# The second layer's modulation products move from the dense attention to the first layer's projection stage

### What does this kernel compute?

```python
def modulation(cond, w_mod, b_mod):
    m = jax.nn.silu(cond) @ w_mod + b_mod          # 1024 -> 6 * 1024, for c and for c_ctx
    return jnp.split(m[:, None, :], 6, axis=-1)

for layer in range(2):
    mod_c = modulation(c_ctx[None, :], w_mod[layer], b_mod[layer])
    mod_s = modulation(c, w_mod[layer], b_mod[layer])
    hc, hs = adaln(xc, mod_c[0], mod_c[1]), adaln(xs, mod_s[0], mod_s[1])
    # layer 0: projection to q, k, v, u_b, v_b; dense attention over latent and context keys, and a gating MLP
    # layer 1: projection to q, k, v; windowed attention
    xc = xc + mod_c[2] * out_c
    xs = xs + mod_s[2] * out_s
    xc = xc + mod_c[5] * conv_ffn(adaln(xc, mod_c[3], mod_c[4]), ...)
    xs = xs + mod_s[5] * conv_ffn(adaln(xs, mod_s[3], mod_s[4]), ...)
```

### What was edited?

The 12 products of layer 1 join the eight of layer 0 behind the projection blocks. They stand four each beside the second to the sixth block, at a rate of 0.36 where it was 0.2 for two each. The filler of the dense attention holds only the output projection and the MLP; its rate is worked out from a total of 262 where it was 298; the first load for layer 1 is no longer issued at the end of the projection stage, and the MLP no longer waits for the last product.

```diff
-        mods = mod_gen(ml[0][4:], "pair10", 3) if L == 0 else None
+        mods = mod_gen(ml[0][4:] + ml[1], "pair10", 3) if L == 0 else None
...
             if g is not None:
                 pr = merge(pr, g, 0.22 if L == 0 else 0.25)
-            if mods is not None and 1 <= i <= 4:
-                pr = merge(pr, take(mods, 2), 0.2)
+            if mods is not None and i >= 1:
+                pr = merge(pr, take(mods, 4), 0.36)
...
         o.need(lds["outP"][0], 1)
-        if L == 0:
-            o.need(ml[1][0], 1)
         o.add("bar", n=o.num("bar"))
...
             w = wout(P, 2, lds["outP"], f"w2{L}", 1, f"b2{L}", 1)
-            if L == 0:
-                w = merge(w, mod_gen(ml[1], f"w2{L}", 1), 1.2)
             yield from w
             first = (("d_wo", o.count["wo"] - 1), ("d_ad", (o.count["ad"] - 1, "tm", 7)), ("p_wo", o.count["wo"] - 1))
-            if L == 0:
-                first += (("d_mod", (23, 1)),)
...
         nslot = 320 if L == 0 else 224
-        total = 262.0 + (36 if L == 0 else 0)
+        total = 262.0
         run(merge(attention(S, f"sc2{L}", 2, f"acc2{L}", 1, 4, 2, LAGS[L]), filler(), 0.96 * total / nslot))
```

### Where does the old version spend its time?

How to read it: one execution, slowest core, us unless ns; L and a number is a source line. 1 busy time by engine, 2 the same in 40 slices (tenths; PEclk the granted TensorE clock), 3 DMA queues, 4 the chain that set the end, 5 groups by cost and what they waited for, 6 DMA issues and landing times.

```text
span 3124.7 us, 47698 instructions; the slowest of 8 cores (3106.4 to 3124.7 us)
## 1 busy us (share of the span) xinstructions
PE 2609.2 (84%) x14688; PEld 1392.7 (45%) x14850; DVE 1709.1 (55%) x2793; ACT 1698.5 (54%) x2340; POOL 832.4 (27%) x855
## 2 busy tenths in 40 slices
PE   1777768899989789999967767677787997999999
PEld 0343324344434356666633333233333443666666
DVE  2455603455521389559535666367777336881881
ACT  1566446788866257337316766356666543660660
POOL 1233201222210134224223444022222112440440
PEclk9988889999999999999989889889999999999999
DMA  9243095212234654674682000622222458339436
GB/s 176 70 102 68 5 191 126 44 38 48 40 78 100 190 127 78 113 141 74 113 163 81 28 28 1 158 48 44 53 44 51 101 123 227 70 62 180 89 62 148
DMA packets 124097, 287.82 MB, mean 92 GB/s; under 512 B 26184, under 2 KB 53576, under 8 KB 110536
## 3 DMA queue, kind: packets, MB, share of 16 engines
q0 software_dynamic: 25792, 145.11, 27.4%
q1 hardware_dynamic: 98056, 139.65, 16.1%
HBM read 376.03 MB, written 53.62 MB: 138 GB/s over the span
## 4 chain that ended last, share of the span: by engine, by line
PE 60%; DMA 11%; DVE 11%; ACT 7%; issue 7%; POOL 1%; SPq 1%; another core or an unknown queue 1%; DVEq 0%; ACTq 0%; POOLq 0%
PE psall L911 36%; PE psall L1074 12%; PE psall L1021 5%; PE psall L1039 5%; DMA xc<-xs 4%; DMA xc<-xp 3%; ACT PT L1191 3%; DVE xc L1334 2%; DVE zt L1446 1%; DMA rb<-r_mid 1%; PE psall L964 1%; DVE asb L1410 1%; DMA mring<-w_mod 1%; PE psall L939 1%; DVE PT L1403 1%
## 5 line engine op out<-in xcount | busy, mean ns | idle before, releaser
L911 PE MATMUL psall<-h,ring 128*128 128x343 bf16 (+2 forms) x5595 | 965.7, 330 | 96.4 <-DVE zt L1448 60.4
L1191 ACT ACTIVATE PT<-psall,gn 128x1024 bf16<-128x1024 f32 (+1 forms) x592 | 628.7, 1104 | 413.3 <-PE psall L1021 392.5
L911 PEld LDWEIGHTS psall<-h,ring 128*128 128x128 bf16 x5632 | 543.5, 98 | 495.1 <-issue 150.3
L1198 ACT ACTIVATE zt<-psall,cwT 128x341 f32<-128x341 f32 (+2 forms) x704 | 472.5, 671 | 357.7 <-PE psall L911 314.5
L1074 PE MATMUL psall<-actT,ring 128*128 128x341 bf16 (+2 forms) x2803 | 473.1, 327 | 9.3 <-DVE actT L1455 8.0
L1074 PEld LDWEIGHTS psall<-actT,ring 128*128 128x128 bf16 x2816 | 274.5, 98 | 195.8 <-issue 15.8
L1039 PE MATMUL psall<-PT,VA 128*128 128x512 bf16 (+3 forms) x1222 | 321.5, 355 | 35.6 <-DVE asb L1410 31.3
L1546 POOL TENSOR_TENSOR actT<-zt,zt 128x341 bf16<-128x341 f32 (+1 forms) x264 | 240.1, 910 | 404.0 <-ACT zt L1205 262.8
L1021 PE MATMUL psall<-QA,KT 128*128 128x512 bf16 (+3 forms) x1223 | 324.6, 357 | 25.9 <-DVE dummy L898 17.2
L1442 DVE SCALAR_TENSOR_TENSOR zt<-psall,cwT,zt 128x342 f32<-128x342 f32 (+1 forms) x528 | 303.2, 574 | 57.7 <-DVE zt L1440 3.7
L1440 DVE SCALAR_TENSOR_TENSOR zt<-psall,cwT,zt 128x342 f32<-128x342 f32 (+1 forms) x528 | 298.9, 566 | 4.8 <-ACT zt L1198 3.1
(11 more groups left out here) (145 smaller groups left out, 2552.1 us busy)
## 6 DMA issues: line engine op xcount, KB each, us to landing
ring<-w_up POOLq DMA_DIRECT2D x66, 1024.0 KB, 8.6
ring<-w_down POOLq DMA_DIRECT2D x48, 704.0 KB, 9.8
xc<-xs SPq DMA_DIRECT2D x128, 256.0 KB, 6.2
mring<-w_mod POOLq DMA_DIRECT2D x24, 1024.0 KB, 12.8
xc<-xp SPq DMA_DIRECT2D x64, 256.0 KB, 9.2
xs<-xc SPq DMA_DIRECT2D x64, 256.0 KB, 7.5
xc<-xs SPq DMA_DIRECT2D x64, 170.5 KB, 17.4
rb<-r_mid SPq DMA_DIRECT2D x36, 256.0 KB
```

The costliest lines, as they stand in the source:

```text
L911: last = mm(out, lhsT=l, rhs=r, start=(i == 0), stop=(i == len(pairs) - 1))
L1191: ac(out=pt[:, :, 0:w], in_=score(s)[:, :, 0:w], func=AF.Exp, bias=negB[:, st.L:st.L + 1], scale=0.125).then_inc(*sg["a_x"].mark(g))
L1198: ac(out=buf[(s["ph"], st.L)]["zt"][s["x"] % (7 if st.S else 4)][:, 0:ln], in_=one_bank(s["fring"], s["m"])[:, a0:a0 + ln], func=AF.Identi ...
```

### What were the times without the change?

| | |
|---|---|
| time, median of 3 runs | 3274.36 us (3135.83 to 3431.87) |
| the profiled execution's own time | 3126.28 us |
| its span (cores: 3106.4 to 3124.7 us) | 3124.7 us |
| PE / PEld busy | 2609.2 us (84%) / 1392.7 us (45%) |
| DVE / ACT / POOL busy | 1709.1 us (55%) / 1698.5 us (54%) / 832.4 us (27%) |
| mean granted TensorE clock, core 2 | 0.947 |
| DMA | 287.82 MB, mean 92 GB/s |
| `mring<-w_mod` loads | 24 of 1024 KB, median 12.8 us from issue to landing |
| chain that ended last | PE 60%, DMA 11%, DVE 11%, ACT 7%, issue 7% |

### Did it help?

Faster: a run takes 0.56% less time than it did.

| | before | after |
|---|---|---|
| time, median of 8 runs | 3156.85 us (3123.26 to 3431.87) | 3118.57 us (3106.83 to 3314.07) |
| the profiled execution's time | 3126.28 us | 3117.28 us |
| its cores' spans, slowest and mean | 3124.7, 3113.9 us | 3115.7, 3091.7 us |
| mean span of the cores, averaged over 7 and 5 executions | 3111.1 us | 3093.7 us |
| first barrier, mean of 8 cores (range) | 388.0 us (379.5 to 394.3) | 412.7 us (405.0 to 420.3) |

The ratio after to before is 0.9944, 95% interval 0.9927 to 0.9960: 17.5 us less on 3126.

What follows compares the result with a forecast made beforehand. The prediction took the dense attention as bound by PE once under way, its beginning held by products, waits and slow clock. Adding 20 us and saving 36 gave -16 us from 3126: 3110 us, range 3076 to 3144.

Steps and rivals of the forecast that it cites:

- 36 us saved in the dense attention: Dense attention's beginning, 386 to 560 us: of 174 us some 73 are products, waits and slow clock; half, 36 us, saved.
- 20 us added to the projection stage: Projection stage: twelve more products, each costing 0.94 us of PE and 0.7 us for a bank-pair turn, together 20 us.
- DMA, 0.38 busy, has room for two more MB in a block: Projection stage blocks: DMA at 0.38 can take two more MB in a block; no time was added for the loads.
- The other side: Loads late or turns costing 2.5 us: projection stage loses 40 us and more, dense attention returns 15; about 3151 us.
- The total: Whole kernel: 20 - 36 = -16 us from 3126, so 3110 us; within 2% given chance 0.91.
- the prediction's price: Projection stage: each product costs 0.94 us of PE plus 0.7 us for its turn in the three rotating bank pairs.

### Where the prediction failed, and why its total came near

The main cause of the measured outcome: each modulation product brings a load of 1 MB, and these loads are the larger part of what the dense attention gave back, and a large part of what the projection stage lost. At the start of the dense attention the twelve loads cost 20.6 us (645.9 us with them, 625.3 without); in the projection stage all 20 loads that now stand there, eight of which stood there before, cost 21.4 us (first barrier 412.7 us with them, 391.3 without). What the eight alone cost before the change was not measured, so the added 24.7 us are not split exactly. The dense attention gives back 11.9 us more than the projection stage loses, about what the matmuls cost in the dense attention, and they are nearly free where they stand now; that the net gain comes from there is argued from these figures and not shown by a run. The kernel is 0.56% faster (ratio 0.9944, 0.9927 to 0.9960).

*36 us saved in the dense attention.* Right in size: 36.6 us, 645.9 to 609.3. It was taken as half of the waits, low clock and products in that stage's first 174 us, and half was a guess, so the closeness is in part luck. The runs give its parts: 20.6 us are the loads; cutting 24 of the 32 matmuls of each product took off a further 8.9 us, which for all 32 is an estimate of 11.9; some 4 us of the 36.6 are not assigned. Leaving out the loads alone raised the granted clock in the stage's first 83 us on core 5 from 0.79 to 0.91 and TensorE's busy time there from 53.35 to 71.18 us. The slower pace of the filler is no part of it: with the old pace the stage takes 609.4 us.

*20 us added to the projection stage, as TensorE's 0.94 us and 0.7 us of waiting for a turn in the bank pairs, for each product.* This step failed, in its reasons more than in its size: 24.7 us were measured, and cutting either term of the price gave the stage nothing back. With a quarter of the second layer's matmuls left the barrier stood at 413.0 us against 412.7, so TensorE's own time is not paid in the stage as a whole. With two products in one turn, and the second layer's loads out, the blocks that hold them took 170.3 us against 170.1 on the same four cores. Dropping VectorE's reading of these products, with all loads out, took off nothing either (392.2 against 391.3). By blocks, the second and third are 9.7 us longer than before the change, and without loads 4.3 us shorter than before; the fourth and fifth are 9.2 us longer, of which 6.1 go with the second layer's loads; the sixth is 6.3 us longer, and that is open.

*DMA, 0.38 busy, has room for two more MB in a block.* This is the premise that failed: the prediction put the loads at nothing. The mean share did stay moderate, at 0.54 in the third block, but a single transfer took much longer beside the loads. The store of new keys, 256 KB, took 8.5 and 10.7 us on core 2 where it took 2.0 and 2.9 with no product's load; ScalarE waits for its buffer, VectorE for ScalarE, TensorE for VectorE. The kernel before already paid for this with its two loads a block, 9.1 and 7.5 us on the same core, so the change added to the second of the two stores: TensorE's wait behind it, in the third block, grew from 1.6 to 4.7 us (means of eight cores). The Trainium skill, page "DMA: Bandwidth & Descriptors", section "Queues, rings and completion order", says that each DMA engine takes turns between the queues it has work for, a packet at a time. By that, transfers of GpSimd's and SyncE's queues slow each other, and the trace agrees: 2.5 us at the median without the loads and 9.6 with them.

*The other side: loads that land too late with one ahead.* It was named as the way to a slower kernel and it did happen, at a smaller size: on core 2 TensorE waits 2.04 and 2.78 us for a load in the fourth and fifth block, and leaving out the second layer's loads shortens these two by 3.0 and 3.1 us.

*The total.* 3110 us were predicted and 3118.57 is the median after; 16 us were forecast and the ratio gives 17.5. This agreement is partly luck: at the second barrier the mean core is 11.9 us ahead, 36.6 less 24.7. The rest arises behind it, where both kernels have the same steps in the same order and the prediction expected nothing: the mean core takes 2080.0 us from there to the end before and 2069.7 after, in one profiled execution each. The difference goes with the change: it is 2070.4 to 2070.9 us in the three profiled executions that moved the products and changed something else (the old pace, a quarter of the matmuls, the second layer's loads out), and 2081.7 with the products in their old place and their loads out. It is large in these two executions: the averages over 7 and 5 executions, 3111.1 and 3093.7 us, would leave 5.5 us for it if the second barriers stand there as they do here. No run isolates its cause. A shorter projection stage does not lead to it: with all loads out of that stage the second barrier comes at 1004.8 us instead of 1022.0, but the stretch behind it takes 2095.8 us. So the 21.4 us are the loads' price in that stage, and no run shows them in the kernel's time.

*Open.* The sixth block of the projection stage is 6.3 us longer with four products beside it, near the 6.6 us that the prediction's price makes for four. But neither loads nor reads explain it, a quarter of the matmuls took off 1.1 us, and two products in one turn 1.3 us on four cores. The place of the products in TensorE's order is one candidate that was not tried.

### What carries over to other kernels?

Moving work to a stage with idle engines moves its loads too: price the loads by what else is in flight there, and not by the stage's mean DMA share. Look for a small transfer that some buffer waits for, here a store of 256 KB, and read its time from issue to landing, since it can grow nearly fourfold (2.5 to 9.6 us at the median here) beside loads of 1 MB, at DMA engines that are 0.54 to 0.64 busy. Then see whether the time won in a stage reaches the end of the kernel: the 21.4 us that the projection stage gave back without its loads did not. A matmul's own time counts in a stage where TensorE leads, and can count for nothing where it waits for results; one run with a part of the matmuls left out tells which.

### What was not expected of the hardware?

Leaving out twelve 1 MB loads at the start of the dense attention raised TensorE's granted clock from 0.79 to 0.91 over the first 83 us on core 5 (from 0.80 to 0.90 as the mean of eight cores), with no change to the matmuls: TensorE was busy for 71.18 us of them where it had been for 53.35. With those loads in flight, SyncE needed up to 7.04 us to issue one small transfer on that core, and two took 10.58 us together; without them the same two took 1.20 us. A store of 256 KB from SBUF, 2.0 to 2.9 us with no product's load in the stage, took 8.5 to 10.7 us in stretches whose mean DMA share was 0.64 and 0.54.
